# Second product's first weights ahead of X's spill, sums of token tiles in another order, late remainders among the first groups

**Trace summary.** One profiled execution on the slowest core, in us unless ns is written; L12 is line 12 of the kernel. 1 busy time (PEld: TensorE's weight loads), 2 busy tenths in 40 slices (PEclk: granted clock), 3 DMA queues, 4 the chain that ended last, 5 costly groups with the idle time before them and its releaser, 6 DMA issues.

```text
span 1442.6 us, 20864 instructions
## 1 busy us (share of the span) xinstructions
PE 1376.1 (95%) x7682; PEld 1163.6 (81%) x7682; DVE 880.6 (61%) x1541; ACT 706.0 (49%) x1428; POOL 712.8 (49%) x547
## 2 busy tenths in 40 slices
PE   5999999979999999999999999999799999999998
PEld 3876787958888888989767867788689989899896
DVE  4477864676655565564663588626765655655646
ACT  4376825644434444444551367637544444444442
POOL 1430413675444656555342578625765565555550
PEclk9999999989999999999999999999899999999999
DMA  9524271533454412212455200034223222131213
GB/s 352 158 95 146 66 255 60 190 114 120 132 190 175 147 59 89 88 62 85 161 182 174 88 2 1 1 117 175 103 89 100 77 88 88 63 113 59 88 59 146
DMA packets 97915, 164.32 MB, mean 114 GB/s; under 512 B 11084, under 2 KB 49688, under 8 KB 97816
## 3 DMA queue, kind: packets, MB, share of 16 engines
q1 hardware_dynamic: 86176, 157.23, 31.8%
q10 hardware_dynamic: 11640, 5.76, 1.6%
HBM read 154.82 MB, written 8.16 MB: 113 GB/s over the span
## 4 chain that ended last, share of the span: by engine, by line
PE 43%; DVE 3%; POOL 1%; issue 1%; DMA 1%; ACT 1%; DVEq 0%; ACTq 0%; POOLq 0%
PE PS L2002 12%; PE PS L2004 12%; PE PS L2003 12%; PE PS L2344 1%; PE PS L2333 1%; DMA RAW<-in_w_ffn_out 1%; PE PS L2312 1%; PE PS L2313 1%; PE PS L2052 1%; DVE MXR L1637 1%; PE PS L2296 0%; PE PS L2289 0%; POOL GG L1524 0%; PE PS L2092 0%; DVE HF L1767 0%
## 5 line engine op out<-in xcount | busy, mean ns | idle before, releaser
L1578 POOL TENSOR_TENSOR WLU<-RAW,WHU 128x512 fp32r<-128x512 f32 x340 | 454.8, 1363 | 393.9 <-ACT WHU L1222 393.8
L1222 ACT CAST WHU<-RAW 128x512 fp32r<-128x512 f32 x340 | 197.3, 618 | 251.7 <-PE PS L2004 115.1
L2002 PE MATMUL PS<-WHU,MXR 128*128 128x512 f32 x640 | 256.0, 400 | 22.6 <-issue 18.2
L2003 PE MATMUL PS<-WLU,MXR 128*128 128x512 f32 x640 | 253.0, 395 | 0.0
L2004 PE MATMUL PS<-WHU,MXR 128*128 128x512 f32 x640 | 252.6, 395 | 0.0
L1915 DVE TENSOR_TENSOR ACC<-ACC,PS 128x512 f32<-128x512 f32 x260 | 177.6, 684 | 94.7 <-PE PS L2004 93.6
L1573 POOL TENSOR_TENSOR WL<-RAW,WH 128x512 fp32r<-128x512 f32 x84 | 117.9, 1438 | 213.4 <-ACT WH L1213 196.0
L2002 PE MATMUL PS<-HH,WHU 128*128 128x320 f32 (+2 forms) x576 | 179.1, 311 | 4.0 <-POOL HL L1547 3.9
L2004 PE MATMUL PS<-HH,WLU 128*128 128x320 f32 (+2 forms) x576 | 178.6, 310 | 0.0
L2003 PE MATMUL PS<-HL,WHU 128*128 128x320 f32 (+2 forms) x576 | 178.4, 310 | 0.0
L2002 PEld LDWEIGHTS PS<-WHU,MXR 128*128 128x128 f32 x640 | 121.6, 190 | 58.7 <-issue 26.8
(11 more groups left out here) (266 smaller groups left out, 2634.6 us busy)
## 6 DMA issues: line engine op xcount, KB each, us to landing
RAW<-in_w_ffn_in SPq DMA_DIRECT2D x32, 1024.0 KB, 5.5
RAW<-in_w_ffn_out SPq DMA_DIRECT2D x32, 1024.0 KB, 4.9
RAW<-in_w_mod SPq DMA_DIRECT2D x18, 1024.0 KB, 6.1
GG<-in_w_mod SPq DMA_DIRECT2D x13, 1024.0 KB, 7.3
MX<-in_w_mod SPq DMA_DIRECT2D x11, 1024.0 KB, 5.2
RAW<-in_w_in_even SPq DMA_DIRECT2D x7, 1024.0 KB, 5.3
RAW<-in_w_qkv SPq DMA_DIRECT2D x6, 1024.0 KB, 7.7
xd<-X SPq DMA_DIRECT2D x10, 512.0 KB, 11.0
```

What stands on the lines that cost most here:

```text
L1222: nc.scalar.copy(unit_view(WHU, u), unit_raw(u["ld"], u["of"])).then_inc(u_hi, 1)
L1578: nc.gpsimd.tensor_tensor(unit_view(WLU, u), unit_raw(u["ld"], u["of"]), unit_view(WHU, u).bitcast(f32), ALU.subtract)\
L2002: MM(out, wh, xh, start=first, stop=False, skip_group_check=reopens)
L2003: MM(out, wh, xl, start=False, stop=False, skip_group_check=reopens)
```

**Timings so far.**

| | us |
|---|---|
| median of 3 runs | 1443.42 (1442.95 to 1443.94) |
| the profiled execution | 1444.74, its span 1442.6 |
| TensorE busy | 1376.1 (95%) |
| VectorE, ScalarE, GpSimd busy | 880.6, 706.0, 712.8 |

**Reference program.**

```python
xs = xs + mod_s[2] * rmsnorm(ys, norm_mix_post[layer])
hs = modulate(rmsnorm(xs, norm_ffn_pre[layer]), mod_s[3], mod_s[4])
xs = xs + mod_s[5] * rmsnorm(jnp.square(jax.nn.relu(hs @ w_ffn_in[layer])) @ w_ffn_out[layer], norm_ffn_post[layer])
```

**Change tried.** Four edits. The load of pair 0's second-product weights is asked for before the two blocks of `w_mod`, and SyncE issues it before the spill of X. The step "comb" 0 goes ahead of "nsq", comb 1 behind it with the four remainders of part 0 at its end, and comb 2 stands ahead of the sixth direct product and not behind it (comb 1 stood there before). The cast of unit k = 8 is placed at event 4; by the placing rule k = 8 and 9 come to event 4, k = 10 and 11 to event 5, pair 2's A11 and A12 to event 6, and all others stay. The remainders of pair 1's two late direct products go five events behind their product and not one: to the fourth and fifth group of pair 0.

```diff
@@ -192,8 +192,8 @@
         w1_load(0)
         w1_load(1)
+        w2_load(0)
         asked = fill[0] + (mod_load(*fill.pop(0)),)
-        w2_load(0)
         step("norm", ph=ph, t=TT - 1)
@@ -208,12 +208,12 @@
         direct(1, 0, 0)
         direct(1, 1, 0)
-        step("nsq", layer=layer, rest=[(p, (f, 0)) for p in (0, 1) for f in (0, 1)])
         step("comb", layer=layer, c=0)
+        step("nsq", layer=layer)
+        step("comb", layer=layer, c=1, rest=[(p, (f, 0)) for p in (0, 1) for f in (0, 1)])
         direct(0, 0, 1)
-        step("comb", layer=layer, c=1)
+        step("comb", layer=layer, c=2)
         direct(0, 1, 1)
-        step("comb", layer=layer, c=2)
         w1_load(2)
@@ -302,7 +302,7 @@
             elif k == 8:
-                at = max(1, place[order[3]] + 4)
+                at = 4
@@ -344,7 +344,7 @@
                 if s["part"]:
-                    steps[events[e + 1]].setdefault("rest", []).append((s["p"], (s["f"], s["part"])))
+                    steps[events[e + (1 if s["p"] == 0 else 5)]].setdefault("rest", []).append((s["p"], (s["f"], s["part"])))
@@ -1146,10 +1146,6 @@
-                if ld["kind"] == "w2s" and ld["p"] == 0:
-                    for t in range(TT):
-                        sp.wait_ge(x_new, TT * 2 * ld["layer"] + t + 1)
-                        sp.dma_start(XD[t], X[:, t, :]).then_inc(x_out[t], 16)
                 if RAW_NO[i] >= RAWN:
@@ -1164,6 +1160,10 @@
                 sp.dma_start(raw_dst(i, ld), dram_view(ld)).then_inc(raw_in[RAW_NO[i] % RAWN], 16)
+                if ld["kind"] == "w2s" and ld["p"] == 0:
+                    for t in range(TT):
+                        sp.wait_ge(x_new, TT * 2 * ld["layer"] + t + 1)
+                        sp.dma_start(XD[t], X[:, t, :]).then_inc(x_out[t], 16)
```

**Outcome.** The edit saved 0.86% of the run time.

The changed kernel takes 1430.34 us (median of 4 runs, 1429.34 to 1431.57) against 1443.18 of the kernel before in the same runs: a ratio of 0.9914, 95% interval 0.9897 to 0.9931, so 12.8 us less (10 to 15). The forecast was 1425.1 in a range of 1414 to 1432. The profiled execution took 1429.34, its span 1427.2: 15.4 less than the profiled one before. Single executions differ by more than that gap: the fifth direct product of layer 0, ahead of which the code is nearly the same in all kernels here, began anywhere from 270.85 to 275.18 us. It was 47.36 us in layer 0 and 48.84 in layer 1; it is 40.60 and 40.38.

What follows compares the result with a forecast made beforehand. VectorE's queue was taken to hold TensorE at pair 0's third output group in each layer. Gains of 9.2 + 9.1 = 18.3 us took the profiled 1444.74 to 1426.4, as a median 1425.1; range 1414 to 1432.

Steps and rivals of the forecast that it cites:

- The groups, step by step: Pair 0's ten output groups: VectorE's queue stepped through with GpSimd waits, pair 2's product starting at 312.2 in layer 0.
- idle time of 2.4 us at group five: Group five waits for copy three, held behind sum S2 and GpSimd's units: TensorE idle 2.4 us.
- gate columns 307.6: VectorE among the groups: gate columns done at 307.6, after a late remainder at 307.0 and before copy six at 308.2.
- The gap at group eight: Group eight waits for VectorE's copy six: TensorE idle 2.8 us.
- The other two signs on that list: Wrong if the first group's copy comes after 297, or the stretch is under 17 or over 22 us.
- A gap that stays: Rival, 0.16: sums 3 come 3 us later, group five idles 5.4 us, clock falls; 4.2 gained a layer, 1435.0.
- The stretch: First group to pair 2's first product: 19.5 us in both layers, against 28.68 in layer 0 and 28.56 in layer 1.
- Groups without a stall: Rival, 0.13: VectorE never holds TensorE among the ten groups; 29.3 us gained, 1414.1.
- The lock rule: VectorE operations with two SBUF inputs and GpSimd ones reading SBUF exclude each other for the whole instruction; stretch 19.5 us.
- mean lengths: Alternative sizing: 1.0 us per SBUF operation, 1.6 behind GpSimd's long one; stretch about 17 us, total 1420.2.
- X's tiles held the sums: Rival, 0.05: a tile of X lands 5 us after 274.5, delaying the sums; about 6 us a layer gained, 1431.4.
- a lower clock: Rival "Slower", 0.03: TensorE at 1.2 GHz from the first idle time through all ten groups; 4.9 a layer, 1453.2.

Runs made afterwards that it cites:

- load_only: The kernel before with only the second product's first weights loaded ahead of the modulation blocks and X's spill, all else as before; 1428.45 us, ratio 0.9907.
- no_load: The changed kernel with that load put back behind the modulation blocks and X's spill, the rest of the change kept; 1430.17 us.
- warm: The changed kernel with 14 unread matmuls of 256 columns in TensorE's idle time ahead of the fifth direct product, both layers; 1429.58 us.
- pool_zero: The changed kernel with GpSimd writing zeros in place of ten low-half operations a layer, so reading nothing there; low halves left out of the result; 1413.85 us.
- rests_back: The changed kernel with pair 1's late remainders put back one event behind their product; 1427.17 us, ratio 0.9897.
- gates_late: The changed kernel with the modulation row's turn and its gate columns behind the tenth group, not the fifth; 1423.67 us, ratio 0.9873.

**Why the prediction was right, and where it was not.**

- **The bound.** Right. VectorE's queue held the third group, and it was late because ScalarE stood for the weights: the load alone cured it (load_only). That the rest of the change would do the same without the load was not seen, though most of it was in the text: the casts had moved behind the landing.
- **The load's place.** Issued at 255.41, forecast 255.5. The modulation blocks went 1.8 us later than before and nothing waited. X's last tile cost nothing, as forecast, but only because of the early load (no_load).
- **The first sums to the first copy.** Sums from 272.46 (forecast 272.6), remainders from 279.33 (279.5) to 284.04 (284.4), late remainders done at 292.0 (292.8). The copy came at 295.87 and not at 294.2, because TensorE reached the groups 1.5 us later, with its clock low in the direct products. The prediction named this event only for layer 1 and took layer 0's 16.9 us as fixed. It cost nothing (warm).
- **The groups, step by step.** Wrong in two steps that nearly cancel, and this is luck. The idle time of 2.4 us at group five did not come. Part of that was mis-stepped: where the groups begin as early as forecast the gap is 1.3 us (warm), since GpSimd has A11's low half some 0.6 us sooner than I had it (295.12 there is 297.8 in the time of the trace before; forecast 298.4). The rest was hidden because the groups began 1.5 us later than forecast. And "gate columns 307.6" was mis-sized: I gave three operations 0.6 us as if they copied out of PSUM, but two have both inputs in SBUF and waited as any other, 2.4 us from 305.57 to 308.01. The gap at group eight was 3.99 and not 2.8, and the eighth group began at 308.71 against a forecast of 308.3.
- **The clock.** This step failed. I had the three groups from the eighth on at full pace, 3.9 us; they took 5.8 in layer 0 (308.71 to 314.51) and 5.6 in layer 1. At full clock they take 4.3 (14.3 for ten, in pool_zero), so 0.4 of the error is my sum and 1.5 and 1.3 are the low clock behind the gap. Splitting or shortening the gap (rests_back, gates_late) kept the clock at 1.00. The prediction's own list says "I am wrong ... if the clock is 0.5 among the groups": it was, for some 3.4 us (0.73, 0.50, 0.50 and 0.56 in the four microseconds from 309). The other two signs on that list did not come. What happened is a small form of the rival "A gap that stays".
- **The stretch.** From the first group it was 20.3 and 20.1 us, forecast 19.5, near by the luck just named. From the fifth direct product to P1 layer 0 was forecast at 38.2 and took 40.6: 0.5 for the later eighth group and 1.9 for the last three. In layer 1 I counted the 19.5 from a first group that the low clock in the direct products had made 1.6 us late, although VectorE's queue does not start from there; that gave 39.8 against 40.4 measured, and made the forecast look better than its working.
- **The sum.** By the traces' stretch 6.8 + 8.5, 15.2 us unrounded, forecast 18.3; by the medians 12.8. The rest lies between single executions: the profiled one before stood 1.6 above the median of its runs, the one after 1.0 below. The median, 1430.34, lies in the range but above the 1420 to 1429 that the forecast gave itself.
- **The rivals.** "Groups without a stall" was priced at 29.3 us of gain, with no waits for GpSimd; pool_zero, which is near that case, gained 27.6. The lock rule and not the mean lengths sized the waits: 1420.2 by mean lengths was further off. X's tiles held the sums only where the load was late (no_load); a lower clock came behind one gap, not through all ten groups.
- **A reading.** Of the two copies that the prediction puts beside GpSimd's long operation, only the one at 304.03 overlaps it. The claim stands all the same: in the trace after the copy at 302.32 took 0.68 us with GpSimd at work.

**What to carry to other kernels.**

When one engine's queue holds another's, find the one wait that made the queue late and ask which parts of a change remove it: here the early load removes the wait, and so does the rest of the change without it, and together they are worth no more than either. Count a VectorE operation with two SBUF inputs at its own length plus what is left of GpSimd's current operation, however small it is (0.17 us became 1.0 to 1.25 here); keep the tiny ones out of a stretch where both engines are full. An idle time on TensorE is to be counted with the low clock behind it, but only where TensorE is then the bound: behind the last gap the low clock cost 1.3 to 1.5 us a layer, in the direct products nothing, as VectorE was the bound behind them.

**What the runs showed of the hardware.**

- A VectorE operation with two inputs in SBUF waited for GpSimd's current one however small it was: 8 columns took 1.01, 1.18 and 1.25 us where 0.17 is its length, and the last of these ended within 0.02 us of GpSimd's operation (gates_late). 384 columns took 1.83 for 0.55.
- A VectorE copy out of PSUM of 512 columns took 0.68 us with GpSimd at work (302.32 in the trace after).
- GpSimd's memset of 128x512 took about 0.5 us and held no VectorE operation (pool_zero).
- Behind an idle time of 2.02 us on TensorE the clock fell to 0.50 in the changed kernel (276 to 278 us) and not in the kernel before at the same place with the same 2.02 us, where the following products took 16.9 us. The same place went the one way or the other in 14 and 8 of 22 stretches; filled with unread matmuls it stayed at full clock in six of six. What decides it without them stays open.
